# Expert rows gathered jointly, u and v in one 8 KB row, into ten shared slots, with the selector weights formed on POOL

### Which function is being tuned?

```python
def peer_block(xc, w_query, sub_keys, expert_u, expert_v):
    ...
    eid = jnp.take_along_axis(cid, pos, axis=-1).reshape(C, PEER_HEADS * PEER_TOPK)
    g = jax.nn.softmax(top_s, axis=-1).reshape(C, PEER_HEADS * PEER_TOPK)
    u = expert_u[eid]
    act = jax.nn.gelu(jnp.einsum('cd,ced->ce', xc, u).astype(jnp.float32))
    return jnp.einsum('ce,ced->cd', (g * act).astype(xc.dtype), expert_v[eid])
```

### Which lines change?

The host lays the two expert tables side by side as one table with rows of 8 KB, so that one gather per token brings u and v into one of ten shared slots. A group is four tokens instead of eight. A slot is free once the matmuls of its group have read the v half, so a group's four gathers wait for the matmuls of the group ten tokens earlier. The gated share and the selector weights are formed by POOL, ahead of that wait, instead of by DVE; the dots and the gelus have two buffers. To make room, the tables of indices and gates become a ring of four tiles, the residual has no tile of its own any more and is loaded into one that is used for something else, and the arena shrinks a little. The matmuls of a group stand at the first step of the next group in PE's stream.

```diff
-TB = 8
+TB = 4
 BAND = 32
 GROUPS = 4
 BB = BAND // TB
 QB = P // TB
 NB = NTOK // TB
 STEPS = TB * (NB + 1)
-LENT = NTOK - TB
-U_SLOTS = 8
-V_SLOTS = 8
+SLOTS = 10
+RING = 4 * P
...
-        self.idx, self.gate = sb("idx", [P, NTOK], I32), sb("gate_r", [P, NTOK])
-        self.u_rows, self.v_rows = sb("u_rows", [P, U_SLOTS, D]), sb("v_rows", [P, V_SLOTS, D])
+        self.idx, self.gate = sb("idx", [P, RING], I32), sb("gate_r", [P, RING])
+        self.rows = sb("uv_rows", [P, SLOTS, 2 * D])
         self.xn, self.sums = sb("xn_tile", [P, D]), sb("sums", [P, D])
-        self.resid, self.y_out, self.gfin = sb("resid", [P, D]), sb("y_out", [P, D]), sb("gfin", [P, D])
+        self.y_out, self.gfin = sb("y_out", [P, D]), sb("gfin", [P, D])
         self.dots, self.acts, self.share, self.stat = (
-            sb("dots", [P, TB]), sb("acts", [P, TB]), sb("share_w", [P, TB]), sb("y_stat", [P, 4]))
+            sb("dots", [P, 2, TB]), sb("acts", [P, 2, TB]), sb("share_w", [P, TB]), sb("y_stat", [P, 4]))
         self.w_sel = sb("w_sel", [P, 2, TB, BAND])
         self.xb, self.acc = s.ps("xb", [P, 2, D]), s.ps("y_acc", [P, D])
-        self.u_landed = [sem(f"u_landed{i}") for i in range(U_SLOTS)]
-        self.v_landed = [sem(f"v_landed{i}") for i in range(V_SLOTS // GROUPS)]
+        self.landed = [sem(f"rows_landed{i}") for i in range(SLOTS)]
...
-                if n >= U_SLOTS:
-                    pool.wait_ge(self.dot_done, n - U_SLOTS + 1)
+                if n >= SLOTS and (n - SLOTS) % TB == 0:
+                    self.weigh(pool, (n - SLOTS) // TB)
+                    pool.wait_ge(self.rows_free, TB * ((n - SLOTS) // TB + 1))
                 nc.gpsimd.indirect_dma_start(
-                    self.u_rows[:, n % U_SLOTS, :], None, a["expert_u"][0],
-                    bass.IndirectOffsetOnAxis(ap=self.idx[:, n:n + 1], axis=0)).then_inc(self.u_landed[n % U_SLOTS], 16)
-            if b >= 0 and t % GROUPS == GROUPS - 1:
-                first = TB * b + t - GROUPS + 1
-                if LENT <= first < LENT + U_SLOTS:
-                    pool.wait_ge(self.dot_done, NTOK - U_SLOTS + first - LENT + GROUPS)
-                elif first >= LENT:
-                    pool.wait_ge(self.v_free, first + GROUPS - V_SLOTS - U_SLOTS)
-                elif first >= V_SLOTS:
-                    pool.wait_ge(self.v_free, first + GROUPS - V_SLOTS)
-                for n in range(first, first + GROUPS):
-                    rows, landed = self.value_slot(n)
-                    nc.gpsimd.indirect_dma_start(
-                        rows, None, a["expert_v"][0],
-                        bass.IndirectOffsetOnAxis(ap=self.idx[:, n:n + 1], axis=0)).then_inc(landed, 16)
+                    self.rows[:, n % SLOTS, :], None, a["expert_uv"],
+                    bass.IndirectOffsetOnAxis(ap=self.idx[:, n % RING:n % RING + 1], axis=0)).then_inc(self.landed[n % SLOTS], 16)
+
+    def weigh(self, pool, k):
+        nc = self.nc
+        if k >= 2:
+            pool.wait_ge(self.rows_free, TB * (k - 1))
+        if k:
+            pool.wait_ge(self.w_ready, k)
+        pool.wait_ge(self.gelu_done, k + 1)
+        nc.gpsimd.tensor_tensor(self.share[:], self.acts[:, k % 2, :], self.gate[:, TB * k % RING:TB * k % RING + TB],
+                                ALU.mult).then_inc(self.share_ready, 1)
+        pool.wait_ge(self.share_ready, k + 1)
+        nc.gpsimd.tensor_tensor(self.w_sel[:, k % 2], self.c.rep[:].unsqueeze(1).to_broadcast((P, TB, BAND)),
+                                self.share[:].unsqueeze(2).to_broadcast((P, TB, BAND)), ALU.mult).then_inc(self.w_ready, 1)
+
+    def pool_end(self, pool):
+        for k in range((NTOK - SLOTS - 1) // TB + 1, NB):
+            self.weigh(pool, k)
 
...
+            if b >= QB and TB * (b % QB) + t == 6:
+                tile = b // QB - 1
+                sp.wait_ge(self.y_summed, P // BAND * (tile + 1))
+                self.load_tile(sp, self.far.x_res, self.sums, self.resid_landed, tile)
+            if b >= QB and TB * (b % QB) + t == 26:
                 tile = b // QB - 1
                 sp.wait_ge(self.y_ready, tile + 1)
                 sp.dma_start(a["y_prompt"][tile * P:(tile + 1) * P, :], self.y_out[:]).then_inc(self.out_landed, 16)
-                self.load_tile(sp, self.far.x_res, self.resid, self.resid_landed, tile + 1)
 
...
-            if b >= 0 and t % GROUPS == GROUPS - 1:
-                self.combine(pe, b, t)
+            if b >= 0 and t == 0:
+                self.combine(pe, b)
...
-    def combine(self, pe, b, t):
-        nc, t0 = self.nc, t - GROUPS + 1
-        k, fresh = b // BB, b % BB == 0 and t0 == 0
-        if t0 == 0:
-            pe.wait_ge(self.w_ready, b + 1)
-        first = TB * b + t0
-        if LENT <= first < LENT + U_SLOTS:
-            for n in range(first, first + GROUPS):
-                pe.wait_ge(self.u_landed[n % U_SLOTS], 16 * (NTOK // U_SLOTS + 1))
-        else:
-            turn, slot = divmod((first if first < LENT else first - U_SLOTS) // GROUPS, V_SLOTS // GROUPS)
-            pe.wait_ge(self.v_landed[slot], 16 * GROUPS * (turn + 1))
+    def combine(self, pe, b):
+        nc, k, fresh = self.nc, b // BB, b % BB == 0
+        pe.wait_ge(self.w_ready, b + 1)
         for half in range(0, D, HALF):
             if fresh and k:
                 pe.wait_ge(self.acc_read, 2 * (k - 1) + half // HALF + 1)
-            for g in range(GROUPS):
-                n = t0 + g
-                last = nc.tensor.matmul(self.acc[g * BAND:(g + 1) * BAND, half:half + HALF], self.w_sel[:, b % 2, n, :],
-                                        self.value_slot(TB * b + n)[0][:, half:half + HALF],
-                                        start=fresh, stop=(b % BB == BB - 1 and t == TB - 1))
-        last.then_inc(self.v_free, GROUPS)
+            for g in range(TB):
+                last = nc.tensor.matmul(self.acc[g * BAND:(g + 1) * BAND, half:half + HALF], self.w_sel[:, b % 2, g, :],
+                                        self.rows[:, (TB * b + g) % SLOTS, D + half:D + half + HALF],
+                                        start=fresh, stop=(b % BB == BB - 1))
+        last.then_inc(self.rows_free, TB)
...
             if t == TB - 1 and b + 1 < NB:
                 act.wait_ge(self.dot_done, TB * (b + 2))
-                nc.scalar.activation(self.acts[:], self.dots[:], ACT.Gelu_apprx_tanh).then_inc(self.gelu_done, 1)
+                if b >= 1:
+                    act.wait_ge(self.share_ready, b)
+                nc.scalar.activation(self.acts[:, (b + 1) % 2], self.dots[:, (b + 1) % 2], ACT.Gelu_apprx_tanh).then_inc(self.gelu_done, 1)
...
-                dve.wait_ge(self.u_landed[n % U_SLOTS], 16 * (n // U_SLOTS + 1))
+                if t == 0 and ub >= 2:
+                    dve.wait_ge(self.gelu_done, ub - 1)
+                dve.wait_ge(self.landed[n % SLOTS], 16 * (n // SLOTS + 1))
+                u = self.rows[:, n % SLOTS, 0:D]
                 nc.vector.tensor_tensor_reduce(
-                    out=self.u_rows[:, n % U_SLOTS, :], in0=self.u_rows[:, n % U_SLOTS, :], in1=self.xb[:, n // BAND % 2, :],
-                    scale=1.0, scalar=0.0, op0=ALU.mult, op1=ALU.add, accum_out=self.dots[:, t:t + 1]).then_inc(self.dot_done, 1)
+                    out=u, in0=u, in1=self.xb[:, n // BAND % 2, :],
+                    scale=1.0, scalar=0.0, op0=ALU.mult, op1=ALU.add, accum_out=self.dots[:, ub % 2, t:t + 1]).then_inc(self.dot_done, 1)
...
-            if t == TB - 1 and ub < NB:
-                if b >= 1:
-                    dve.wait_ge(self.v_free, TB * b)
-                dve.wait_ge(self.gelu_done, ub + 1)
-                nc.vector.tensor_tensor(self.share[:], self.acts[:], self.gate[:, TB * ub:TB * (ub + 1)],
-                                        ALU.mult).then_inc(self.share_ready, 1)
-                dve.wait_ge(self.share_ready, ub + 1)
-                nc.vector.tensor_tensor(self.w_sel[:, ub % 2], self.c.rep[:].unsqueeze(1).to_broadcast((P, TB, BAND)),
-                                        self.share[:].unsqueeze(2).to_broadcast((P, TB, BAND)), ALU.mult).then_inc(self.w_ready, 1)
...
+        if r >= RING // P:
+            act.wait_ge(self.tok.w_ready, QB * (r - RING // P + 1))
...
+                tok.pool_end(pool)
...
+    laid["expert_uv"] = _np.concatenate([_np.asarray(laid.pop(x))[0] for x in ("expert_u", "expert_v")], axis=1)
```

More of the change, by code:

```diff
@@ L1752, in __init__ @@
         sb, sem = s.sb, s.sem
-        self.idx, self.gate = sb("idx", [P, NTOK], I32), sb("gate_r", [P, NTOK])
-        self.u_rows, self.v_rows = sb("u_rows", [P, U_SLOTS, D]), sb("v_rows", [P, V_SLOTS, D])
+        self.idx, self.gate = sb("idx", [P, RING], I32), sb("gate_r", [P, RING])
+        self.rows = sb("uv_rows", [P, SLOTS, 2 * D])
         self.xn, self.sums = sb("xn_tile", [P, D]), sb("sums", [P, D])
-        self.resid, self.y_out, self.gfin = sb("resid", [P, D]), sb("y_out", [P, D]), sb("gfin", [P, D])
```

(62 more changed lines are left out.)

### What does the profiler show before the change?

How to read it: one execution, slowest core, us unless ns; L and a number is a source line. 1 busy time by engine, 2 the same in 40 slices (tenths; PEclk the granted TensorE clock), 3 DMA queues, 4 the chain that set the end, 5 groups by cost and what they waited for, 6 DMA issues and landing times.

```text
span 3370.6 us, 28708 instructions
## 1 busy us (share of the span) xinstructions
PE 2039.1 (60%) x8758; PEld 802.2 (24%) x8758; DVE 2152.6 (64%) x5536; ACT 707.2 (21%) x1341; POOL 2070.8 (61%) x2144
## 2 busy tenths in 40 slices
PE   5989466574888577645684656435643564355443
PEld 2444232231554133311231212101200121011000
DVE  5253788987576576623464968755875677568653
ACT  2361222222233244301220211101210121011001
POOL 0200377776667666733565777777777777777774
PEclk9989787786899777866697878656866777677656
DMA  3342599999999999999999999999999999999997
GB/s 113 123 171 81 220 383 391 395 373 404 397 419 419 415 418 378 375 393 369 412 403 421 419 406 419 419 420 420 419 416 420 419 413 415 420 419 409 410 419 296
DMA packets 347556, 1251.33 MB, mean 371 GB/s; under 512 B 43258, under 2 KB 49402, under 8 KB 343052
## 3 DMA queue, kind: packets, MB, share of 16 engines
q0 software_dynamic: 304128, 1107.43, 81.8%
q1 hardware_dynamic: 43276, 142.07, 11.2%
HBM read 1219.39 MB, written 29.96 MB: 371 GB/s over the span
## 4 chain that ended last, share of the span: by engine, by line
POOL 24%; DMA 19%; DVE 17%; PE 14%; issue 12%; ACT 3%; DVEq 0%; ACTq 0%; POOLq 0%
POOL v_rows L1806 13%; POOL u_rows L1793 11%; DMA u_rows<-expert_u,idx 8%; DMA v_rows<-expert_v,idx 8%; DVE u_rows L1952 7%; PE y_acc L1878 4%; PE pair L1562 2%; PE pair L2085 1%; PE pair L599 1%; DMA arena<-cache_kT 1%; DMA arena<-cache_v_old 1%; PE pair L1030 1%; PE pair L1009 1%; DVE arena L2213 1%; DVE arena L1115 1%
## 5 line engine op out<-in xcount | busy, mean ns | idle before, releaser
L1952 DVE CUSTOM_DVE_ANT_0 u_rows<-u_rows,xb 128x1024 f32<-128x1024 f32 x1056 | 1272.2, 1215 | 589.1 <-DMA u_rows<-expert_u,idx 575.2
L1793 POOL DMA_INDIRECT u_rows<-expert_u,idx x1056 | 1017.8, 964 | 670.6 <-issue 266.1
L1878 PE MATMUL y_acc<-v_rows,w_sel 128*32 128x512 f32 x4192 | 790.5, 888 | 917.0 <-DMA v_rows<-expert_v,idx 868.1
L1806 POOL DMA_INDIRECT v_rows<-expert_v,idx x1048 | 1015.1, 969 | 472.6 <-issue 309.3
L1878 PEld LDWEIGHTS y_acc<-v_rows,w_sel 128*32 128x32 f32 x4192 | 150.0, 140 | 1411.0 <-issue 865.5
L2085 PE MATMUL pair<-arena 128*128 128x512 f32 x576 | 284.0, 629 | 0.0
L1910 ACT ACTIVATE acts<-dots 128x8 f32<-128x8 f32 x132 | 27.4, 208 | 862.0 <-DVE dots L1952 861.4
L599 PE MATMUL pair<-arena 128*128 128x272 f32 (+1 forms) x576 | 151.4, 421 | 2.0 <-DVEq L770 1.8
L2085 PEld LDWEIGHTS pair<-arena 128*128 128x128 f32 x576 | 108.6, 202 | 174.3 <-issue 174.3
L2113 PE MATMUL pair<-arena,selx 128*128 128x64 f32 x264 | 56.2, 380 | 123.7 <-DVE arena L2235 94.9
L599 PEld LDWEIGHTS pair<-arena 128*128 128x128 f32 x576 | 109.4, 192 | 51.0 <-issue 29.8
(11 more groups left out here) (297 smaller groups left out, 2466.6 us busy)
## 6 DMA issues: line engine op xcount, KB each, us to landing
u_rows<-expert_u,idx POOLq DMA_INDIRECT x1056, 10.8
v_rows<-expert_v,idx POOLq DMA_INDIRECT x1048
arena<-w_in_tiles SPq DMA_DIRECT2D x32, 512.0 KB, 5.6
arena<-w_query_by_group SPq DMA_DIRECT2D x8, 2048.0 KB, 19.9
arena<-cache_kT SPq DMA_DIRECT2D x8, 1792.0 KB, 16.1
arena<-cache_v_near SPq DMA_DIRECT2D x8, 1024.0 KB, 11.0
arena<-x_prompt SPq DMA_DIRECT2D x12, 512.0 KB, 7.4
arena<-cache_v_old SPq DMA_DIRECT2D x8, 768.0 KB, 11.9
```

Of the source, the lines that this page charges most:

```text
L1793: nc.gpsimd.indirect_dma_start(self.u_rows[:, n % U_SLOTS, :], None, a["expert_u"][0], bass.IndirectOffsetOnAxis(ap=self.idx[:, n:n + 1], ...
L1806: nc.gpsimd.indirect_dma_start(rows, None, a["expert_v"][0], bass.IndirectOffsetOnAxis(ap=self.idx[:, n:n + 1], axis=0)).then_inc(landed, 16)
L1878: last = nc.tensor.matmul(self.acc[g * BAND:(g + 1) * BAND, half:half + HALF], self.w_sel[:, b % 2, n, :], self.value_slot(TB * b + n)[0][ ...
L1952: nc.vector.tensor_tensor_reduce(out=self.u_rows[:, n % U_SLOTS, :], in0=self.u_rows[:, n % U_SLOTS, :], in1=self.xb[:, n // BAND % 2, :], ...
```

### How long did it take before?

| | us |
|---|---|
| median of 3 runs (lowest, highest) | 3380.09 (3375.27, 3380.36) |
| span of the profiled execution | 3370.6 |
| busy: PE, DVE, POOL, ACT | 2039.1, 2152.6, 2070.8, 707.2 |
| first u gather, last v gather (start) | 378.5, 3342.0 |
| POOL idle until a dot freed a u slot | 176.4 |
| POOL idle until the matmuls freed v slots | 159.6 |
| POOL idle ahead of gathers with no releaser shown ("issue") | 266.1 and 309.3 |
| moved by the gathers | 1107.43 MB of 1251.33 MB |

### What did the forecast say?

The prediction took DMA transfers as the limit, 1107 MB at 419 GB/s being 2643 us. Minus 45 us for faster packets, plus 19 us for dry transfers and tail, made about 25 us less: 3355 us, between 3275 and 3450.

### What happened to the run time?

Run time went up by 2.0%.

The changed kernel takes 3446.38 us in the median of 4 runs (3443.68 to 3449.25), the kernel before 3379.06 us; the ratio is 1.0203 with a 95% interval of 1.0189 to 1.0218. It is slower by 67 us. The profiled execution took 3446.22 us, its span is 3444.4 us.

A forecast was written before the change was run, and what follows sets the result against it.

The forecast's parts named there:

- minus 45 us for a higher rate: Gain term of the sum: a lower cost per packet with 8 KB rows shortens the 2643 us of transfers by 45 us.
- The stream is at the limit of the transfers: From the first gather on, DMA transfers at 419 GB/s limit, POOL's issue just level; halving gathers leaves it about 1.25 of 2.5 us.
- A rate 1 to 2% higher with 8 KB packets, 25 to 50 us: Gather stream: estimated gain from lower cost per packet, no row pricing it, taking 25 to 50 us from 2643 us.
- About 6.5 us from dot to next gather, covered by 15 us of queued transfers: Way to a free slot through dot, gelu, POOL, matmuls and gather; six queued tokens cover it in quiet stretches.
- Beside the mixer several us more, 15 us in all: Beside the mixer, busier PE and DVE make groups wait longer and transfers run dry now and then: 15 us added.
- The way to the other side that the prediction named: Strongest contrary case: 8 KB packets no faster, DMA engines starved beside the mixer 5% of some 1500 us: 3455 us; no chance given.
- The 4 us for a longer tail: End of the kernel: a longer tail, adding 4 us to the sum.
- DVE loses the share and the weights, but that is off the path: DVE sheds share, weights and 132 gelu waits with 142.5 us idle time among them; no gain counted where transfers limit.

### Why was the prediction wrong?

The prediction was 3355 us, between 3275 and 3450 us, so about 25 us less than before; measured were 3446.38 us, 67 us more, a ratio of 1.0203 (1.0189 to 1.0218). The time lies just inside the range, but the kernel moved the other way. Of the terms of the sum, minus 45 us for a higher rate came to nothing where the stream runs undisturbed, and 15 us for transfers that run dry beside the mixer came to about 80 us.

**The main cause.** The loss lies in the stretch in which the mixer runs beside the stream (403 GB/s before, 376 GB/s after, 80 us over 1200 us), and two parts of the change make it together. A joint slot is held past its own dot, until all four dots of its group, the gelu, the weights and the matmuls are done; and the matmuls stand at the first step of the next group, where PE has to wait for those weights ahead of the mixer's work. With each slot freed by its own dot the ratio was 1.0124 (the matmuls then read one constant row, and the v rows are gathered and not used); with the matmuls two steps later alone 1.0119; with both 0.9999 (0.9990 to 1.0009). Each by itself gives back about two fifths, both the whole. How this comes about was read from the traces: between 800 and 2000 us the pauses without a gather's packet add up to 7 us before, 93 us in the changed kernel, 61 us with the slots freed by their dots and 46 us with both edits. DVE goes for 20 us and more without a dot at a handful of places, in both kernels at much the same ones (up to 26 us before, up to 37 us after). At one of them, the wait for the weights w_out, before, a dot freed a u slot for a gather 1.5 us later, and the transfers went on at 420 and 410 GB/s through the stand and behind it. After, the next gather came 7.4 us after DVE's first dot, and the DMA engines moved 55 GB/s for 14 us. That place is the clearest; at two other stands the rate of the kernel before fell too, to 329 and 310 GB/s, with its DMA engines busy throughout (share 1.02 and 1.01). Each part seems to hide the other: with the matmuls two steps later alone DVE's wait for PE in the attention fell from 85.9 to 49.0 us, and its wait for rows rose from 204.4 to 318.5 us. With both edits the stretch itself isn't wholly restored (396 GB/s, some 21 us short of 403); 408 instead of 384 GB/s from 400 to 800 us make up for it, and why that part is faster wasn't taken apart.

**"The stream is at the limit of the transfers."** Right where no mixer runs. From 2200 to 3200 us both kernels move 417 GB/s, though POOL is busy for 754 us in one and 438 us in the other. The halved issue on POOL bought nothing there.

**"A rate 1 to 2% higher with 8 KB packets, 25 to 50 us."** Wrong where the stream runs undisturbed: it was worth nothing there. (From 400 to 800 us the rate did rise by 2%, from 384 to 392 GB/s, 8 us; what raised it isn't shown.) The packets do take less time in sum. The queue's lines of the page, before and after (packets, MB, share of 16 engines' span):

```profile
q0 software_dynamic: 304128, 1107.43, 81.8%
```

```profile
q0 software_dynamic: 152064, 1107.36, 78.7%
```

81.8% of 3370.6 us are 2757 us, 78.7% of 3444.4 us are 2711 us, 1.7% less, and still the rate in the quiet stretch is 417 GB/s in both. The share there went from 1.02 to 1.01, which fits packets that overlapped a little before and overlap less now. The mistake in this term was to let a smaller cost per packet count as a higher rate; no row had shown that the cost of packets set the rate.

**"About 6.5 us from dot to next gather, covered by 15 us of queued transfers."** Nearly right for a quiet stretch, and covered there, as the 417 GB/s show. The timeline of the changed kernel there, from the last dot of a group to the gather that it frees:

```profile
2841.26 1.22 DVE L1949 CUSTOM_DVE_ANT_0 uv_rows<-uv_rows,xb 128x1024 f32<-128x1024 f32 x1 [0.47 <-DMA uv_rows<-expert_uv,idx]
...
2842.52 0.21 ACT L1904 ACTIVATE acts<-dots 128x4 f32<-128x4 f32 x1
...
2842.90 0.20 POOL L1798 TENSOR_TENSOR share_w<-acts,gate_r 128x4 f32<-128x4 f32 x1 [2.74 <-ACT acts L1904]
...
2843.18 0.40 POOL L1801 TENSOR_TENSOR w_sel<-rep,share_w 128x128 f32<-128x128 f32 x1
...
2843.63 3.54 PE L1870 MATMUL y_acc<-uv_rows,w_sel 128*32 128x512 f32 x16 [2.87 <-POOL w_sel L1801]
...
2847.48 0.97 POOL L1787 DMA_INDIRECT uv_rows<-expert_uv,idx  x1 [3.90 <-PE y_acc L1870]
```

That is 6.2 us to the start of the gather and 7.2 us with it, where the prediction's 6.5 us had counted it in.

**"Beside the mixer several us more, 15 us in all."** This is the term that was mis-sized and the step that failed: by the rates it came to about 80 us. The prediction reasoned that PE and DVE are busier beside the mixer; the rows it named say so for PE (344 of 500 us beside the mixer, 266 in the quiet stretch) but not for DVE (311 and 353 us). A busy share was the wrong thing to look at in any case. The prediction added up the links of the chain and left out what DVE, ACT and PE do between them in their own streams: a stand of 20 us or more in one of them comes on top of the chain, and all three lie on the way to a free slot now. The way to the other side that the prediction named, 8 KB packets no faster and transfers dry beside the mixer for 5% of some 1500 us, 3455 us in all, was what happened, within 9 us. The 4 us for a longer tail were 7 us from the start of the last gather to the end.

**"DVE loses the share and the weights, but that is off the path."** Not off the path: with the weights back on DVE the changed kernel took 1.0294 times the time before instead of 1.0203, 0.9% more. DVE then waited 147.8 us for gelus from 800 to 2000 us.

**Rivals that fell.** The kernel before in groups of four took 1.0042 (1.0029 to 1.0055), 14 us, of which the rate beside the mixer (401 for 403 GB/s) accounts for some 6 us; so the group's size alone doesn't starve the transfers. Nine slots instead of ten cost some 11 us (a single run), with the rates of ten slots both beside the mixer (376 GB/s) and in the quiet stretch, so the number of slots by itself weighs little. With the gelu two and the matmuls three steps later, and the slots therefore held longer, the kernel took 1.0348 times the time before. TensorE's granted clock doesn't order the times: it was 0.757 in the profiled execution of the changed kernel and in that of this last run, and an execution of the kernel before at 0.760 took 3372 us.

**Open.** More than ten slots weren't tried. The runs that free a slot before its matmuls let these read a constant row; no run does that with the slots held, so what it is worth by itself isn't shown, and a kernel that uses its v rows can't free a joint slot so early. Two such runs can be compared, both with that row and with the matmuls two steps later: slots freed once the weights are formed gave 1.0066 (1.0046 to 1.0087), freed by their own dots 0.9999, so these 23 us come from the earlier freeing, or from the weights that POOL forms behind the gathers there. That the two parts give more together than the sum of each (0.0204 against 0.0079 and 0.0084) fits two limits that hide each other, as the rise of DVE's wait for rows shows; it wasn't taken apart further.

### What carries over to other kernels?

When two transfers are merged into one, their buffer is held until the later of their two uses: price the whole way from landing to free, with the longest time for which any engine on that way stands in other work, not the sum of its instructions alone. In the stretch of this stream that was limited by transfers alone, half the issues and rows twice as large were worth nothing. Place an in-order engine's wait a few steps behind the work that releases it, and look at what each of the two limits hides before judging either by one run.

### What did the hardware show?

Indirect gathers of 128 rows occupy POOL for the same time with rows of 4 KB (964 ns) and of 8 KB (971 ns). The rate in the quiet stretch didn't depend on the row either: 417 GB/s over 1000 us with both; over 25 us the changed kernel reached 424 GB/s. The Trainium skill (DMA: Bandwidth & Descriptors, Bandwidth) gives 425 GB/s for a transfer of 16 MB and 435 GB/s as the ceiling of the ports; the rates here stand just under the first.
